# Forget attention's key sums and maxima in one VectorE pass, two heads' low halves a step later, one gate's groups ending by tiles

### What is the reference?

```python
logf = jax.nn.log_sigmoid(f_logit + f_bias)
c = jnp.cumsum(logf, axis=1).transpose(0, 2, 1)
for blk in range(S // FOX_BLOCK):            # 128 queries each
    t0, t1 = blk * FOX_BLOCK, (blk + 1) * FOX_BLOCK
    s = jnp.einsum('bhtd,bhsd->bhts', qh[:, :, t0:t1], kh[:, :, :t1]) * scale
    s = s + c[:, :, t0:t1, None] - c[:, :, None, :t1]
    s = jnp.where(mask, s, -jnp.inf)
    pr = jax.nn.softmax(s, axis=-1)
    outs.append(jnp.einsum('bhts,bhsd->bhtd', pr, vh[:, :, :t1]))
...
merged = gate_a * (y_a @ w_branch_a) + gate_b * (y_b @ w_branch_b)
x = x + merged @ w_out
```

### Which lines change?

In the forget attention the pass that adds the query's sum and the key sums, and the reduction for the maximum that follows it, become one `tensor_tensor_reduce` that adds the key sums, negates and takes the minimum; the query's sum is no longer added (softmax does not change with it), so its transposes on TensorE and its copy (`foxf 2`, `ctok`) are dropped. For all three attentions, VectorE's low half of a finished pair of heads moves from the end of a step to the beginning of the next (the last pair stays at the end). The groups of "gateF" end by tiles: the last two slots' 24 matmuls are ordered tile by tile, six each, and an attention step that stood behind the last slot but one now comes behind the last, after the take of the group.

```diff
 def by_tile(name, g):
-    return 4 if name in ("out1", "out2", "down1", "down2", "pgate") and g == 1 else 1
+    if name in ("out1", "out2", "down1", "down2", "pgate") and g == 1:
+        return 4
+    return 2 if name in ('gateF',) else 1
...
-                    if k == p.kc - 1 and (by_tile(name, g) == 1 or name == "pgate"):
+                    if by_tile(name, g) == 2 and k == p.kc - 2:
+                        behind[n + 1] = behind.pop(n, []) + behind.get(n + 1, [])
+                    elif k == p.kc - 1 and (by_tile(name, g) < 4 or name == "pgate"):
                         s.append(("take", name, g, 0, 4))
                         if fill:
-                            s.append(("fill", name, g, k))
+                            s.extend(("fill", name, g, kk) for kk in range(p.kc - min(by_tile(name, g), 2), p.kc))
...
-                    e.activation(ring, ring, ACT.Exp, scale=-1.0 if kind == "A" else 1.0,
+                    e.activation(ring, ring, ACT.Exp, scale=-1.0,
...
         def att_dve(e, kind, i, link):
+            if finished_pair(i - 1) is not None:
+                outputs_rest(e, kind, finished_pair(i - 1), link)
...
-                        link(e.scalar_tensor_tensor(out=ring[:, 0:n], in0=ps[b][:, 0:n], scalar=ctok[:, i % TB, head:head + 1],
-                                                    in1=c_rows[:, head, 0:n], op0=ALU.add, op1=ALU.add))
+                        link(e.tensor_tensor_reduce(out=ring[:, 0:n], in0=ps[b][:, 0:n], in1=c_rows[:, head, 0:n],
+                                                    scale=-1.0, scalar=3e38, op0=ALU.add, op1=ALU.min,
+                                                    accum_out=mneg[:, 1, j:j + 1]))
                         e.nop().then_inc(bank_free[b], 1)
-                        e.tensor_reduce(mneg[:, 1, j:j + 1], ring[:, 0:n], axis=AX.X, op=ALU.max, negate=True).then_inc(a_["s_ready"], 1)
+                        e.nop().then_inc(a_["s_ready"], 1)
...
-            pair = finished_pair(i)
-            if pair is not None:
-                e.wait_ge(a_["yhi"], pair + 1)
-                ... (the low half, now in outputs_rest)
+            if i == STEPS + LAG:
+                outputs_rest(e, kind, finished_pair(i), link)
...
-                elif x == ("foxf", 2):          # VectorE: copy to ctok; TensorE: four transposes
...
```

More of the change, by code:

```diff
@@ L244, in bank_uses @@
             take(x, 6)
-        elif x[0] == "foxf" and x[1] != 1:
+        elif x == ("foxf", 0):
             take(x, 5)
@@ L340, in two_block_kernel @@
         fx = place("fx", [NH, 3, S])
-        ctok = place("ctok", [P, TB, NH])
         decay = place("decay", [P, HH, NH])
@@ L459, in two_block_kernel @@
         ff = {n: sem(f"fox_{n}") for n in (
-            "w_hi", "w_lo", "mm", "x", "l", "c", "ct", "saved", "rows")}
+            "w_hi", "w_lo", "mm", "x", "l", "c", "saved", "rows")}
         p_full, p_done, p_hi, p_lo = (sem(n) for n in ("p_full", "p_done", "p_hi", "p_lo"))
@@ L1118, in take_dve, with outputs_rest @@
                                     m_hi[:, j, :].bitcast(F32), ALU.subtract).then_inc(mixlo_ready, 1)
+        def outputs_rest(e, kind, pair, link):
+            a_ = A[kind]
+            e.wait_ge(a_["yhi"], pair + 1)
+            b, use = USE[("out", kind, pair)]
+            y = kinds(kind)[3]
+            link(e.tensor_tensor(tokens_of(y[1][:, pair, :], kind), ps[b][:, :].rearrange("p (b t) -> p b t", t=P),
+                                 tokens_of(y[0][:, pair, :], kind).bitcast(F32), ALU.subtract))
+            e.nop().then_inc(bank_free[b], 1)
+            e.nop().then_inc(a_["ylo"], 1)
         def att_dve(e, kind, i, link):
@@ L1455, in _ @@
                     e.tensor_scalar(cT, fx[:, 2, :], -1.0, None, ALU.mult).then_inc(ff["c"], 1)
-                elif x == ("foxf", 2):
[L1457 to L1460, removed]
                 elif what in ("hg_decay", "hg_prep", "hg_qk", "hg_merge", "hg_scale", "hg_state", "hg_out"):
@@ L1698, in _ @@
                     mm.then_inc(ff["mm"], 1)
[L1699 to L1705, removed]
                 elif what == "hg_mm":
```

### Where does the old version spend its time?

How to read it: one execution, slowest core, us unless ns; L and a number is a source line. 1 busy time by engine, 2 the same in 40 slices (tenths; PEclk the granted TensorE clock), 3 DMA queues, 4 the chain that set the end, 5 groups by cost and what they waited for, 6 DMA issues and landing times.

```text
span 1632.5 us, 22124 instructions
## 1 busy us (share of the span) xinstructions
PE 1608.7 (99%) x7418; PEld 1278.8 (78%) x7418; DVE 630.0 (39%) x1041; ACT 682.6 (42%) x1176; POOL 746.7 (46%) x585
## 2 busy tenths in 40 slices
PE   8999999999999999999999999999999999999998
PEld 7777767778888888888788777767788888888877
DVE  4134255354344555021576434653532222210224
ACT  5455354434444444234433433654353333322342
POOL 5533366544444444544575323233544444444441
PEclk9999999999999999999999999999999999999999
DMA  6422222222333333333322213222233333333321
GB/s 184 135 74 59 71 72 68 69 91 78 110 97 91 90 90 101 110 97 90 91 60 69 67 53 129 65 71 65 91 91 97 98 96 96 109 99 97 96 84 65
DMA packets 103203, 145.52 MB, mean 89 GB/s; under 512 B 11093, under 2 KB 56894, under 8 KB 102990
## 3 DMA queue, kind: packets, MB, share of 16 engines
q1 hardware_dynamic: 102958, 142.30, 30.1%
q10 hardware_dynamic: 160, 2.11, 0.4%
HBM read 142.24 MB, written 2.13 MB: 88 GB/s over the span
## 4 chain that ended last, share of the span: by engine, by line
PE 93%; DVE 3%; ACT 2%; issue 1%; DMA 1%; SPq 0%; POOL 0%; DVEq 0%; ACTq 0%
PE bank L1583 83%; PE bank L1497 2%; PE bank L1524 2%; PE bank L1512 2%; PE bank L1716 2%; PE bank L1689 1%; PE bank L1737 0%; DMA xtok<-in_x 0%; PE bank L1751 0%; PE bank L1747 0%; DVE gateB L1102 0%; DVE gateF L1102 0%; PE bank L1697 0%; PE bank L1553 0%; ACT work L747 0%
## 5 line engine op out<-in xcount | busy, mean ns | idle before, releaser
L636 POOL TENSOR_TENSOR w_lo<-w_raw,w_hi 128x512 fp32r<-128x512 f32 x516 | 681.8, 1330 | 818.5 <-ACT w_hi L834 817.8
L834 ACT ACTIVATE w_hi<-w_raw 128x512 fp32r<-128x512 f32 x516 | 317.9, 627 | 676.6 <-PE bank L1583 611.1
L1583 PE MATMUL bank<-h_hi,w_lo 128*128 128x512 f32 x1248 | 497.5, 399 | 8.1 <-DVE gateF L1084 3.5
L1583 PE MATMUL bank<-h_hi,w_hi 128*128 128x512 f32 x1248 | 486.8, 390 | 0.0
L1583 PE MATMUL bank<-h_lo,w_hi 128*128 128x512 f32 x1248 | 486.2, 390 | 0.0
L1583 PEld LDWEIGHTS bank<-h_hi,w_lo 128*128 128x128 f32 x1248 | 234.8, 188 | 61.2 <-issue 13.6
L1583 PEld LDWEIGHTS bank<-h_lo,w_hi 128*128 128x128 f32 x1248 | 235.0, 188 | 49.7 <-issue 3.1
L1583 PEld LDWEIGHTS bank<-h_hi,w_hi 128*128 128x128 f32 x1248 | 234.5, 188 | 49.9
L1193 DVE TENSOR_TENSOR bank<-bank,rstd 128x512 f32<-128x512 f32 x88 | 60.1, 700 | 283.6 <-PE bank L1583 283.6
L1583 PE MATMUL bank<-g_hi,w_lo 128*128 128x512 f32 x352 | 137.0, 389 | 0.0
L1583 PE MATMUL bank<-g_hi,w_hi 128*128 128x512 f32 x352 | 136.9, 389 | 0.0
(11 more groups left out here) (281 smaller groups left out, 1798.3 us busy)
## 6 DMA issues: line engine op xcount, KB each, us to landing
w_raw<-in_w_in SPq DMA_DIRECT2D x168, 256.0 KB
w_raw<-in_w_ffn_up SPq DMA_DIRECT2D x88, 256.0 KB
w_raw<-in_w_ffn_down SPq DMA_DIRECT2D x88, 256.0 KB
w_raw<-in_w_ffn_gate SPq DMA_DIRECT2D x88, 128.0 KB
w_raw<-in_w_ffn_up SPq DMA_DIRECT2D x88, 128.0 KB
w_raw<-in_w_out SPq DMA_DIRECT2D x32, 256.0 KB
w_raw<-in_w_branch_a SPq DMA_DIRECT2D x16, 256.0 KB
w_raw<-in_w_branch_b SPq DMA_DIRECT2D x16, 256.0 KB
```

The costliest lines, as they stand in the source:

```text
L636: e.tensor_tensor(w_lo[:, pos % SPLIT_SLOTS, :], w_raw[:, pos % RAW_SLOTS, :], w_hi[:, pos % SPLIT_SLOTS, :].bitcast(F32), ALU.subtract).t ...
L834: e.activation(w_hi[:, pos % SPLIT_SLOTS, :], w_raw[:, r, :], ACT.Copy).then_inc(hi_full, 1)
L1583: mm = e.matmul(ps[banks + n][:, :], l, r, start=k == 0 and i == 0, stop=k == p.kc - 1 and i == 2)
```

### What were the times without the change?

| what | value |
|---|---|
| time, median of 3 runs | 1638.25 us (1635.93 to 1638.51) |
| time of the profiled execution | 1634.27 us |
| span of its profile | 1632.5 us |
| TensorE matmul busy | 1608.7 us, 99% |
| ScalarE, VectorE, GpSimd busy | 682.6, 630.0, 746.7 us (42%, 39%, 46%) |
| granted TensorE clock, mean | 0.999 of full |
| chain that ended last, by engine | PE 93%, DVE 3%, ACT 2%, issue 1%, DMA 1% |
| costliest line | L1583, the tile products: 83% of the chain |

### What was expected?

The prediction took TensorE, matmuls busy for 99% of the span, as the bound. It summed 5.1 us at gateF's wait and 0.34 us for transposes to 5.4 us, 1638.25 to 1632.8, leaned to 1632.5 us, range 1629.5 to 1636.

### Faster or slower?

The edit hardly moved the run time (-0.47%).

| | before | after |
|---|---|---|
| median of 5 runs | 1636.76 us (1635.12 to 1638.51) | 1629.16 us (1627.87 to 1630.15) |
| ratio, 95% interval | | 0.9953 (0.9939 to 0.9966) |
| profiled execution, span | 1634.27, 1632.5 us | 1628.96, 1627.2 us |
| VectorE busy | 630.0 us | 616.1 us |
| TensorE matmul busy | 1608.7 us | 1608.9 us |

The account below looks back on a forecast made before the run.

Parts of the forecast that it names:

- that wait: TensorE at the take of gateF's first group: 3.5 us wait plus 1.6 us tail expected to go, 5.1 us.
- Its reason: VectorE is late at gateF's take because one attention step, begun at 1097.84 us, stands ahead of it in its order.
- The four short waits of the branch product behind the gate: TensorE's four waits of branchF, 1.8 us, follow the pair of VectorE passes per tile and were expected to stay.
- the zero for VectorE's relief: Shorter maximum pass and later low half relieve VectorE where TensorE hardly waits; nothing was counted for them.
- the dropped transposes: Transposes dropped from TensorE were expected to give 0.34 us.
- the starting point: Time of the kernel before, 1638.25 us, from which the predicted gain of 5.4 us was subtracted.
- the ending by tiles: gateF's first tile is ready about 4.2 us before the group's end; a take of 0.7 us a tile keeps up.
- The rival that did not come: Next step's scores or turned probabilities may wait, the old wait returning: about 1638 us; chance of within 0.2% was 0.26.

### Why was the prediction wrong?

**The main cause: VectorE's late takes.** The kernel got 7.6 us faster (0.34 to 0.61%) because VectorE takes finished groups of four tiles out of their PSUM banks earlier (it multiplies them on the way to SBUF; this is the take), so TensorE, busy for 99% of the span, waits less for free banks. Two thirds of the 7.9 us that the traces show behind the start is one wait, for the take of the first group of gateF, the last gate projection, with the slow matmuls behind it. Between two fixed instructions around it TensorE needed 25.32 us before and 20.12 after. The remaining 2.7 us lie in five smaller places.

**What held.** The prediction counted 5.1 us for that wait, 3.5 us of standing and 1.6 us of slow matmuls behind it; 5.2 us came. Its reason held as well: an attention step (two heads, 128 queries) stood ahead of the take in VectorE's order. With only gateF's order changed (its groups end by tiles, the step comes behind the take) the kernel took 1630.56 us beside 1636.62 before, and all of the gain by the trace, 5.13 us, lay in that stretch. The four short waits of the branch product behind the gate stayed at 1.8 us, as foretold. The slow matmuls before the change show in the timeline of TensorE (start, us, idle before in brackets):

```profile
1100.16 0.39 PE L1583 MATMUL bank<-h_hi,w_hi 128*128 128x512 f32 x1
1104.08 0.77 PE L1583 MATMUL bank<-h_hi,w_lo 128*128 128x512 f32 x1 [3.52 <-DVE gateF L1084]
1104.64 0.63 PE L1583 MATMUL bank<-h_lo,w_hi 128*128 128x512 f32 x1
1105.07 0.63 PE L1583 MATMUL bank<-h_hi,w_hi 128*128 128x512 f32 x1
...
1107.15 0.39 PE L1583 MATMUL bank<-h_lo,w_hi 128*128 128x512 f32 x1
```

After 3.52 us of standing the matmuls start 0.43 us apart; in the full-speed rows they start about 0.23 us apart. The granted clock (third column from the right) from 1104 to 1108 us is 0.62 of full, a mean over matmuls at 1.2 and at 2.4 GHz:

```profile
1104.00:1108.00 4.00, 3.92 (x11) 3.20 (x12) 1.72 (x3) 0.00 (x0) 1.15 (x1) 0.62 0.19 70
```

The Trainium skill, "TensorE: Matmul & The Clock Gate", section "Wait — 56ns, not 53.3ns?", gives 426.7 ns from start to start for 512 columns at the low clock and 215.7 ns at the high one, for matmuls back to back. This trace agrees at the low clock (0.43 us) and shows about 0.23 us at the high one, and here the measured spacing decides.

That the 1.6 us came out so well is in part luck: they were read from one trace, and behind another wait of TensorE, of 2.3 to 2.4 us near the start, the same matmuls ran slow in four traces and at full speed in two.

**What failed: the zero for VectorE's relief.** The prediction said that the shorter maximum pass and the later low half (the VectorE subtraction that completes the output of a finished pair of heads) relieve VectorE where TensorE hardly waits, and counted nothing. By the traces they and the dropped transposes gave 2.7 us outside the gate's wait: 0.52 in attention A, 1.06 in attention B, 0.52 and 0.45 in the forget attention, so 2.55 us for the zero, and 0.17 in the stretch that held the transposes. For these 0.34 was foretold; TensorE now stands 0.16 us before the matmuls that followed them. The waits were there to be read before the change: 1.7 us for gateA, a gate of the first block, 0.4 for the forget attention's turned probabilities, 0.3 each for the takes of the projection kB and of the branch product that gateH, the other gate beside the forget attention, is multiplied with. The prediction traced only the longest wait to what stood ahead of it. The short ones also cost more than the view lists: from the start of the transposes ahead of kB's wait of 0.3 us to the first matmul behind it, 0.97 us passed before the change and 0.41 after it. GateA's case has the same shape; VectorE's timeline, before:

```profile
241.97 0.69 DVE L1179 TENSOR_TENSOR yB_lo<-bank,yB_hi 128x512 fp32r<-128x512 f32 x1
242.90 2.48 DVE L1084 TENSOR_TENSOR gateA<-bank,rstd 128x512 f32<-128x512 f32 x4 [0.24 <-DVE yB_lo L1179]
```

and after:

```profile
243.93 2.46 DVE L1088 TENSOR_TENSOR gateA<-bank,rstd 128x512 f32<-128x512 f32 x4
246.30 0.68 DVE L1130 TENSOR_TENSOR yB_lo<-bank,yB_hi 128x512 fp32r<-128x512 f32 x1
```

The low half, 0.69 us and 0.24 us of idling behind it, stood ahead of a take that TensorE was waiting for; after the change it runs behind it. With the low halves moved and nothing else, the kernel took 1632.61 us beside 1636.62; the stretch with gateA fell from 95.00 to 93.93 us and the stretches of attention A, with kB's take, and of that branch product fell by 0.5 us each.

**What failed beside it: the starting point.** The sum started from 1638.25 us, a median of three; five runs gave 1636.76 and seventeen 1636.62. Between the sum, 1632.8, and the measured 1629.16 lie 3.6 us: 1.5 us are the starting point, and the rest, 2.2 us, the gain that was counted too small, 5.4 for 7.6 us. The forecast, 1632.5, had leaned 0.3 us the right way; the time fell just below the foretold range of 1629.5 to 1636.

**What the prediction did not see: the parts replace each other.** It credited gateF's wait to the reordered gate. With the reorder left out and all else changed, the kernel took 1629.67 us (1629.38 to 1630.44) beside 1629.16 (1627.87 to 1630.15) with all, and these ranges overlap: the low half gone from ahead of the take (0.94 us with the idle time behind it) and a shorter pass per head leave a wait of 1.2 us, with no slow matmuls behind it. By the traces the gate part adds 1.4 us to the other two (20.12 against 21.56 us in its stretch), though alone it is worth 5.1. The shorter pass was not run alone; its share is what is left beside the low halves, with which alone the wait was 2.2 us. What a head's pass costs in VectorE's timeline at 384 keys, before:

```profile
1098.17 0.62 DVE L1152 SCALAR_TENSOR_TENSOR work<-bank,ctok,c_rows 128x384 f32<-128x384 f32 x1
1098.93 0.55 DVE L1155 TENSOR_REDUCE mneg<-work 128x1 f32<-128x384 f32 x1
```

and with the change's pass, in the kernel with the reorder left out:

```profile
1097.35 0.56 DVE L1165 CUSTOM_DVE_ANT_0 work<-bank,c_rows 128x384 f32<-128x384 f32 x1
1097.83 0.08 DVE L1165 DVE_READ_ACCUMULATOR2_ANT mneg<- 128x1 f32 x1
```

**Tiles or order.** The prediction let the ending by tiles (each tile of the group finished in turn, not all four at the end) share in hiding the take. With the step moved behind the take and the matmuls left in their old order, the kernel took 1630.12 us and the stretch 20.18 us, the same as with tiles: the takes end 2.55 us before TensorE returns from the step's products.

**The rival that did not come.** The prediction feared that the moved step, now only one slot of twelve matmuls ahead of the next step, would make that one wait. TensorE lists no such wait after the change.

### What carries over to other kernels?

In a kernel bound by one engine, list all waits of that engine, also those of 0.3 us, and for each read what stands ahead of the releasing instruction in its engine's order: a change made for the longest wait may empty the short ones too. Where several parts of a change shorten the same wait, their gains need not add: alone, the reordered gate took 5.1 us off its stretch, and beside the other parts 1.4; only undoing one from the whole tells what it still earns. Measure small gains between fixed instructions of the two traces, behind the start, which alone moved by up to 2.65 us here.

### What did the runs show of the hardware?

The slow matmuls behind a wait were not in proportion to it, and its length alone did not decide whether they came. After waits of 3.5 and 2.2 us for gateF the next twelve matmuls took 4.39 and 4.58 us, with the clock granted at 0.66 and 0.63 of full; after 1.2 us they took 3.00, with the clock granted in full. So 1.0 us less of waiting, from 2.2 to 1.2, went with 2.6 us less in that stretch (24.13 to 21.56). But near the start all six traces have a wait of 2.3 to 2.4 us, for the low half of an operand (`h_lo`), and behind it none of the matmuls started at the slow spacing of 0.42 or 0.43 us in two traces, five in one, seven in two and twelve in one; the granted clock in the first 15 us was 1.00, 1.00, 0.90, 0.97, 0.97 and 0.89. This is what moved the start of one program between 29.20 and 31.85 us up to one fixed matmul. Waits of 2.04 us for the recurrence's gate (`hgate`), in all six traces, and of 1.72 us for gateA, in three, had no slow matmuls behind them. With one trace of each kernel it stays open how much of gateF's tail of slow matmuls would come again in another run.
